# Head sums in two VectorE steps and a ScalarE copy, with token loads and weight splits in another order

## The edit

Five things change; the computation stays the same.

1. `head_sum`: ScalarE copies the low-half product out of PSUM (`copy_by_low`); VectorE adds it to the high-half product over all 128 partitions, and then adds the two halves of partitions. Before, VectorE made one copy and three additions.
2. Heads with odd e: `k_scale` stands ahead of the scan's second half (and of `weigh`), and `k_low` ahead of `weigh`.
3. Tail: `head_sum(14)` stands ahead of `weights_low(15)` instead of behind it.
4. Prologue: the second token pair is loaded and split in two halves too, `first_values` takes the first four channel blocks as two pairs, each by halves of the tokens, and q units 0 to 2 follow blocks 4 to 6; q3 moves behind the sum of squares.
5. Feed-forward start: `split_hi(FFN0 + 4)` alone stands ahead of the squares of `x2`, 5 and 6 follow them; VectorE splits unit 4 ahead of the mean, then 5 and 6; in chunk 0 two units instead of three are split ahead of the hidden half, and four behind it (VectorE split five there).

```
         def x_piece(i):
-            kt, toks = (i // 2, slice(i % 2 * HALF, (i % 2 + 1) * HALF)) if i < 4 else (i - 2, slice(0, SEQ))
+            pair, j = divmod(i, 4)
+            kt, toks = (2 * pair + j % 2, cols(j // 2)) if i < 8 else (i - 4, slice(0, SEQ))
...
             sp.dma_start(raw[:, 0, v_cols(1)], units[0, :, v_cols(1)]).then_inc(raw_in[0], 16)
-            load_x(1, every, x_pair[1])
+            load_x(1, slice(0, NT // 2), x_pair[1])
+            load_x(1, slice(NT // 2, NT), x_late[1])
             load_unit(INDEX["v", 0, 1])
...
             square(0)
-            square(1)
             tokens_high(4)
             tokens_high(5)
+            square(1)
+            tokens_high(6)
+            tokens_high(7)
             square(2)
...
+            def copy_by_low(e):
+                act.wait_ge(av_done, e + 1)
+                if e:
+                    act.wait_ge(o_add, e)
+                nc.scalar.activation(o_of_lo[:, :], OB[e % 2][:, P:2 * P], ACT.Copy).then_inc(o_copied, 1)
...
                 p, h = divmod(e, 2)
+                if e % QUARTER >= 2:
+                    copy_by_low(e - 2)
                 sigmoids(e)
...
                 if e % QUARTER == QUARTER - 1:
+                    copy_by_low(e - 1)
                     weights_high(e)
+                    copy_by_low(e)
...
+            copy_by_low(HEADS - 4)
             weights_high(HEADS - 3)
             sigmoids(HEADS - 2)
+            copy_by_low(HEADS - 3)
             sigmoids(HEADS - 1)
             weights_high(HEADS - 2)
             split_hi(FFN0)
+            copy_by_low(HEADS - 2)
             weights_high(HEADS - 1)
             split_hi(FFN0 + 1)
+            copy_by_low(HEADS - 1)
             split_hi(FFN0 + 2)
...
-            for n in range(FFN0 + 4, FFN0 + 7):
-                split_hi(n)
+            split_hi(FFN0 + 4)
             for c in range(2):
                 act.wait_ge(x2_done, c + 1)
...
-            split_hi(FFN0 + 7)
-            n = FFN0 + 8
+            for n in range(FFN0 + 5, FFN0 + 7):
+                split_hi(n)
+            n = FFN0 + 7
...
-                for m in range(n, min(n + 3, end)):
+                near, far = (2, 6) if f == 0 else (3, 6)
+                for m in range(n, min(n + near, end)):
                     split_hi(m)
...
-                dve.wait_ge(av_done, e + 1)
-                nc.vector.tensor_copy(o_of_lo[:, :], b[:, P:2 * P]).then_inc(o_add, 1)
-                dve.wait_ge(o_add, 3 * e + 1)
-                nc.vector.tensor_tensor(o_part[OWN[h], :], b[OTHER[h], 0:P], o_of_lo[OTHER[h], :], ALU.add).then_inc(o_add, 1)
-                nc.vector.tensor_tensor(oT[OWN[h], p, :], b[OWN[h], 0:P], o_of_lo[OWN[h], :], ALU.add).then_inc(o_add, 1)
-                dve.wait_ge(o_add, 3 * e + 3)
-                nc.vector.tensor_tensor(oT[OWN[h], p, :], oT[OWN[h], p, :], o_part[OWN[h], :],
-                                        ALU.add).then_inc(o_done, 1)
+                dve.wait_ge(o_copied, e + 1)
+                nc.vector.tensor_tensor(o_part[:, :], b[:, 0:P], o_of_lo[:, :], ALU.add).then_inc(o_add, 1)
+                dve.wait_ge(o_add, e + 1)
+                nc.vector.tensor_tensor(oT[OWN[h], p, :], o_part[OWN[h], :], o_part[OTHER[h], :], ALU.add).then_inc(o_done, 1)
+                dve.wait_ge(o_done, e + 1)
...
                 if e % QUARTER:
                     weights_low(e - 1)
+                if h:
+                    k_scale(p + 1, h)
                 if not h or e == 1:
                     scan(e, 0)
                 scan(e, 1)
-                k_scale(p + 1, h)
-                weigh(e)
                 if h:
                     k_low(p + 1, h)
+                else:
+                    k_scale(p + 1, h)
+                weigh(e)
...
             head_sum(HEADS - 3)
+            head_sum(HEADS - 2)
             weights_low(HEADS - 1)
-            head_sum(HEADS - 2)
             head_sum(HEADS - 1)
...
-            n = FFN0 + 6
+            split_lo(FFN0 + 4)
             mean_of_halves(NORM_X2, 1)
-            split_lo(FFN0 + 4)
             split_lo(FFN0 + 5)
+            split_lo(FFN0 + 6)
+            n = FFN0 + 7
...
-                later = n + (6 if f else 8)
-                for m in range(min(n + 3, end), min(later, end)):
+                for m in range(min(n + near, end), min(n + far, end)):
                     split_lo(m)
...
-            for kt in range(KT):
+            for pair in range(2):
+                for half in (range(0, 4), range(4, NT)):
+                    for kt in range(2 * pair, 2 * pair + 2):
+                        first_values(kt, half)
+            for kt in range(4, KT):
                 first_values(kt)
-                if 3 <= kt < KT - 1:
-                    q_unit(kt - 3)
+                if kt < KT - 1:
+                    q_unit(kt - 4)
             pe.wait_ge(sq_added, KT - 1)
...
-            for kt in range(4, KT):
+            for kt in range(3, KT):
                 q_unit(kt)
```

More of the change, by code:

```diff
@@ L202, in encoder_rows @@
         x_pair = [sem(f"x_pair{i}") for i in range(KT // 2)]
-        x_late = sem("x_late")
+        x_late = [sem(f"x_late{i}") for i in range(2)]
         table_ready = sem("table_ready")
@@ L250, in encoder_rows @@
         av_done = sem("av_done")
+        o_copied = sem("o_copied")
         o_add = sem("o_add")
@@ L326, in x_arrived @@
         def x_arrived(i):
-            kt = x_piece(i)[0]
-            return (x_late if i < 4 and i % 2 else x_pair[kt // 2]), 16
+            pair = x_piece(i)[0] // 2
+            return (x_late[pair] if i < 8 and i % 4 >= 2 else x_pair[pair]), 16
         def x_steps(kt, t):
-            return 2 * kt + t // 4 + 1 if kt < 2 else kt + 3
+            return 4 * (kt // 2) + t // 4 * 2 + kt % 2 + 1 if kt < 4 else kt + 5
         def v_cols(j):
@@ L381, in _ @@
             sp.dma_start(raw[:, 0, v_cols(0)], units[0, :, v_cols(0)]).then_inc(v_first, 16)
-            load_x(0, slice(NT // 2, NT), x_late)
+            load_x(0, slice(NT // 2, NT), x_late[0])
             sp.dma_start(raw[:, 0, v_cols(1)], units[0, :, v_cols(1)]).then_inc(raw_in[0], 16)
-            load_x(1, every, x_pair[1])
+            load_x(1, slice(0, NT // 2), x_pair[1])
+            load_x(1, slice(NT // 2, NT), x_late[1])
             load_unit(INDEX["v", 0, 1])
@@ L432, in square @@
             def square(kt):
-                act.wait_ge(*x_arrived(2 * kt if kt < 2 else kt + 2))
-                if kt < 2:
-                    act.wait_ge(x_late, 16)
+                act.wait_ge(x_pair[kt // 2], 16)
+                if kt < 4:
+                    act.wait_ge(x_late[kt // 2], 16)
                 if kt >= 2:
@@ L465, in _ @@
             square(3)
-            tokens_high(6)
+            tokens_high(8)
             split_hi(INDEX["q", 0])
-            tokens_high(7)
+            tokens_high(9)
             square(4)
             split_hi(INDEX["q", 1])
-            tokens_high(8)
+            tokens_high(10)
             square(5)
             split_hi(INDEX["q", 2])
-            tokens_high(9)
+            tokens_high(11)
             square(6)
@@ L586, in _ @@
                 nc.scalar.activation(hidT_hi[:, f % 2, :, :], four(TB[f % 2][:, 0:CHUNK]), ACT.Copy).then_inc(h_hi, 1)
-                for m in range(min(n + 3, end), min(n + 6, end)):
+                for m in range(min(n + near, end), min(n + far, end)):
                     split_hi(m)
-                n = min(n + 6, end)
+                n = min(n + far, end)
             for c in range(2):
@@ L686, in _ @@
             values_low(1)
-            add_square(1)
             tokens_low(4)
             tokens_low(5)
+            add_square(1)
+            tokens_low(6)
+            tokens_low(7)
             add_square(2)
@@ L693, in _ @@
             add_square(3)
-            tokens_low(6)
+            tokens_low(8)
             split_lo(INDEX["q", 0])
-            tokens_low(7)
+            tokens_low(9)
             add_square(4)
             split_lo(INDEX["q", 1])
-            tokens_low(8)
+            tokens_low(10)
             add_square(5)
             split_lo(INDEX["q", 2])
-            tokens_low(9)
+            tokens_low(11)
             add_square(6)
@@ L862, in _ @@
                                         hidT_hi[:, f % 2, :, :].bitcast(F32), ALU.subtract).then_inc(h_lo, 1)
-                later = n + (6 if f else 8)
-                for m in range(min(n + 3, end), min(later, end)):
+                for m in range(min(n + near, end), min(n + far, end)):
                     split_lo(m)
-                n = min(later, end)
+                n = min(n + far, end)
             dve.wait_ge(gain_out_in, 16)
@@ L909, in v_tile, with first_values @@
                 mm.then_inc(v_full, 1)
-            def first_values(kt):
+            def first_values(kt, tiles=range(NT)):
                 u, i = divmod(kt, VKT)
@@ L917, in first_values @@
                 w = slice(i * VW, (i + 1) * VW)
```

(2 more changed lines are left out.)

## The program it belongs to

```
def rmsnorm(x, g):
    return x * rsqrt(mean(x * x) + 1e-6) * g

def stick_breaking_mixer(h, w_qkv, w_o):           # per head, z = q.k / 8, strictly causal
    log_stay = where(before, log_sigmoid(-z), 0)
    log_pass = reverse_cumsum(log_stay) - log_stay
    a = where(before, exp(log_sigmoid(z) + log_pass), 0)
    return concat_heads(a @ v) @ w_o

x = x + rmsnorm(stick_breaking_mixer(rmsnorm(x, g1), w_qkv, w_o), g2)
x = x + rmsnorm((silu(h @ w_g) * (h @ w_u)) @ w_d, g4)        # h = rmsnorm(x, g3)
```

## Baseline

| | |
|---|---|
| time, median of three | 380.13 us (380.0 to 382.03) |
| the profiled execution's own time | 380.14 us |
| its span, slowest core (core 5) | 378.3 us (cores 377.4 to 378.3) |
| mean granted TensorE clock, by core | 0.992 to 0.999 |
| VectorE busy | 292.6 us, 77% |
| ScalarE busy | 207.5 us, 55% |
| units loaded in the feed-forward | 66 of 512 KB |

### Its profile

One profiled execution on the slowest core, in us unless ns is written; L12 is line 12 of the kernel. 1 busy time (PEld: TensorE's weight loads), 2 busy tenths in 40 slices (PEclk: granted clock), 3 DMA queues, 4 the chain that ended last, 5 costly groups with the idle time before them and its releaser, 6 DMA issues.

```text
span 378.3 us, 5352 instructions; the slowest of 8 cores (377.4 to 378.3 us)
## 1 busy us (share of the span) xinstructions
PE 360.2 (95%) x2055; PEld 304.9 (81%) x2055; DVE 292.6 (77%) x430; ACT 207.5 (55%) x316; POOL 11.7 (3%) x20
## 2 busy tenths in 40 slices
PE   7799999989999999999999999999989899999993
PEld 3788988878999878999878999866668688888882
DVE  1789477799961799861798851789879999999973
ACT  3877374855241665241665231554579666777751
POOL 4000202000000000000000000000010000000000
PEclk9999999999999999999999999999999999999999
DMA  6994551112021011021011010789999999999901
GB/s 193 311 299 165 181 133 57 44 28 96 0 61 52 29 45 41 0 67 47 30 39 45 0 57 0 232 268 317 288 336 352 339 327 311 343 345 348 301 10 55
DMA packets 19609, 58.54 MB, mean 155 GB/s; under 512 B 1920, under 2 KB 6272, under 8 KB 19584
## 3 DMA queue, kind: packets, MB, share of 16 engines
q1 hardware_dynamic: 19296, 57.68, 47.0%
q10 hardware_dynamic: 288, 0.53, 0.5%
HBM read 57.68 MB, written 0.52 MB: 154 GB/s over the span
## 4 chain that ended last, share of the span: by engine, by line
PE 50%; issue 25%; DVE 13%; DMA 4%; ACT 4%; SPq 3%; POOL 1%; POOLq 0%; DVEq 0%; ACTq 0%
PE bank L885 13%; PE bank L887 13%; PE bank L886 13%; DMA raw<-in_units 4%; DVE stay L750 4%; PE bank L1016 3%; DVE AT L741 2%; PE bank L1028 2%; DVE kk L734 2%; PE bank L1002 2%; SPq L377 2%; PE bank L1003 1%; ACT kk L503 1%; ACT w_hi L417 1%; ACT AT L518 1%
## 5 line engine op out<-in xcount | busy, mean ns | idle before, releaser
L885 PE MATMUL bank<-w_hi,hnT_hi 128*128 128x256 f32 (+1 forms) x208 | 61.2, 294 | 1.9 <-DVE w_lo L634 1.4
L886 PE MATMUL bank<-w_lo,hnT_hi 128*128 128x256 f32 (+1 forms) x208 | 60.6, 291 | 0.0
L887 PE MATMUL bank<-w_hi,hnT_lo 128*128 128x256 f32 (+1 forms) x208 | 60.6, 291 | 0.0
L885 PE MATMUL bank<-hnT_hi,w_hi 128*128 128x512 f32 x128 | 51.0, 398 | 0.0
L634 DVE TENSOR_TENSOR w_lo_f<-raw_f,w_hi 128x1024 fp32r<-128x1024 f32 x42 | 49.1, 1219 | 1.6 <-ACT w_hi L417 1.6
L750 DVE TENSOR_TENSOR_SCAN stay<-stay,diag_one 128x512 f32<-128x512 f32 x32 | 40.0, 1251 | 13.0 <-ACT A L511 11.8
L887 PE MATMUL bank<-hnT_hi,w_lo 128*128 128x512 f32 x128 | 50.1, 391 | 0.0
L886 PE MATMUL bank<-hnT_lo,w_hi 128*128 128x512 f32 x128 | 49.9, 390 | 0.0
L503 ACT ACTIVATE kk<-k_tmp 64x512 fp32r<-64x512 f32 x32 | 20.2, 632 | 41.5 <-DVE k_tmp L679 41.2
L417 ACT ACTIVATE w_hi<-raw_f 128x1024 fp32r<-128x1024 f32 x42 | 41.7, 1054 | 1.0 <-PE bank L887 0.9
L885 PEld LDWEIGHTS bank<-w_hi,hnT_hi 128*128 128x128 f32 x208 | 39.8, 191 | 3.1 <-DVE w_lo L634 1.8
(11 more groups left out here) (123 smaller groups left out, 712.8 us busy)
## 6 DMA issues: line engine op xcount, KB each, us to landing
raw_f<-in_units SPq DMA_DIRECT2D x42, 512.0 KB, 13.4
raw<-in_units SPq DMA_DIRECT2D x39, 512.0 KB, 5.3
raw_e<-in_units SPq DMA_DIRECT2D x14, 512.0 KB, 14.9
x_in<-in_xT SPq DMA_DIRECT2D x3, 1024.0 KB, 14.5
x_in<-in_xT SPq DMA_DIRECT2D x2, 512.0 KB, 6.2
raw_h<-in_units SPq DMA_DIRECT2D x2, 512.0 KB, 6.9
raw<-in_units SPq DMA_DIRECT2D x2, 256.0 KB, 6.3
g_post<-in_mix_post SPq DMA_DIRECT2D x1, 512.0 KB, 4.4
```

The lines of the kernel that those rows point to most:

```text
L885: nc.tensor.matmul(dst, a_hi_, b_hi, start=start, stop=False)
L886: nc.tensor.matmul(dst, a_hi_, b_lo, start=False, stop=False)
L887: return nc.tensor.matmul(dst, a_lo_, b_hi, start=False, stop=stop)
```

## Measured

The kernel now needs 1.1% less time.

The changed kernel takes 376.11 us (median of 4 runs, 375.41 to 376.44) against 380.28 for the kernel before (380.0 to 382.03): a ratio of 0.9886, 95% interval 0.9867 to 0.9905. The forecast was 373.9. The profiled execution took 375.41 with a span of 373.6 on core 5, against 380.14 and 378.3. In several experiments whole groups of cores ran at a lower clock throughout, so parts of a kernel are compared on undisturbed cores alone.

A forecast was written before the change was run, and what follows sets the result against it. TensorE, busy 95% of the span, was taken as the bound, its stalls caused by VectorE's order. The terms -1.2 - 1.9 - 0.75 - 0.72 + 1.0 - 2.6 = -6.2 gave 373.9 us; own range 372.4 to 375.0, wider 371.9 to 377.8.

The forecast's parts named there:

- -1.9, -0.75 and -0.72: Heads, first three quarters: TensorE's waits for keys go, saving 1.9, 0.75 and 0.72 us.
- the order does the work: Odd heads: the shorter sum alone would move little; VectorE's new order removes the waits, 1.39 us in head 1.
- +1.0 us (bounds 0.5 and 1.5): Tail: `weigh` of head 13 ends later, TensorE stands 1.5 us longer, of which 1.0 is counted as loss.
- -1.2: Prologue: token halves remove waits for block 2, q0 and q1; keys start 1.2 us earlier, bounds 0 and 2.2.
- The moved stall: Prologue: the wait moves to block 4, some 2 us long, as pair 2 still arrives at 19.83; start 22.44 at earliest.
- 24.49 and 1.0: Prologue, block 4 to keys: 24.49 us of TensorE work plus 1.0 of stall at q5.
- the forecast's 48.0: End of the prologue: keys start at about 48.0 instead of 49.19.
- The q5 stall: Prologue: q5 shares q3's slot, q3 now comes behind the sums, so TensorE stalls 1.0 us before q5.
- -2.6: Feed-forward start: unit 4 split ahead of the mean removes three waits, 2.6 us; bounds 0 and 2.6.
- the rival: Feed-forward: loads set the pace and the 2.6 us are lost, giving 376.5 us; chance 0.13.
- The wider range: Whole kernel: 371.9 to 377.8 us, from all waits gone without tail cost to loads and prologue both lost.
- lost loads and a lost prologue: Feed-forward and prologue gains both fail, 377.7 us; singly 376.5 and 375.1, chance 0.13 each.

The follow-up runs named there:

- e6: Kernel before with only VectorE's order in the odd heads changed, head 13 too, old sum kept; no comparable time, heads stage 193.73 against 196.07.
- e5: Kernel before with the head sum alone changed (two VectorE instructions and a ScalarE copy), every order as it was; 381.59 us in one run, no ratio.
- e1: Changed kernel with head 13 alone back in the old order; ratio to the kernel before 0.9865, 374.43 and 375.67 us in two runs.
- e4: Changed kernel with head 13 in the old order and q unit 3 ahead of the norm sums; ratio to the kernel before 0.9796, 371.5 to 373.06 us.
- e8: Kernel before with only the prologue changed (second token pair by halves, q3 behind the norm sums); ratio 1.006 (0.9971 to 1.0149), no verdict.
- e3: Changed kernel with q unit 3 ahead of the norm sums again; ratio to the kernel before 0.9886, 375.43 to 376.39 us.
- e7: Kernel before with only the order of weight splits at the feed-forward's start changed; 380.37 us in one run, no ratio.
- e11: The kernel of e4 run again, on a third chip, as base for two other kernels; 374.55 us in one run.
- e10: The kernel of e4 with the sum of head 14 behind the last weights, as in the kernel before; 374.23 us.

## Review

### Why the prediction was near, and where it missed

**Heads: right in size and place.** Forecast -1.9, -0.75 and -0.72, -3.37 in all. Measured by the starts of the same matmuls on core 5: -1.72, -0.83 and -0.93, of which 0.13 is a further wait for `k_tmp` in the third quarter that the sum left out. In the median over the cores it is 196.07 to 192.74, -3.33. That "the order does the work" holds: e6 has 2.34 of it and e5 0.45. But 0.54 is there only with both, when the shorter sum keeps the weights and `A` in time. The durations assumed for the new forms held: ScalarE's copy 278 ns, VectorE's additions 287 and 286.

```profile
L529 ACT ACTIVATE o_of_lo<-bank 128x128 f32<-128x128 f32 x16 | 4.4, 278 | 16.8 <-PE bank L1054 16.5
```

```profile
L784 DVE TENSOR_TENSOR o_part<-bank,o_of_lo 128x128 f32<-128x128 f32 x16 | 4.6, 287 | 10.2 <-ACT o_of_lo L529 10.1
...
L786 DVE TENSOR_TENSOR oT<-o_part 64x128 f32<-64x128 f32 x16 | 4.6, 286 | 0.5
```

**Tail: the mis-sized term.** "+1.0 us (bounds 0.5 and 1.5)" is what cores 2, 3, 4 and 6 paid: TensorE 1.66 later at the transposes, against 1.5 forecast, less what the shorter sums and the scores gave back (0.4 in e1, which has no such stall: 27.2 against 27.6). The step that failed is the price of the stall: it was taken as the idle time alone. On the other four cores the work behind it ran at half clock, 1.5 to 1.6 more, and the time is that of the slowest core, which in the profile is one of them. That is as much as the whole miss of the profiled execution (375.41 against 373.9). No trace shows the other 0.7, up to the median of 376.11.

**Prologue: -1.2 was -0.7, and 0 on another chip.** The moved stall came where the text put it: on seven cores block 4 waits 1.2 to 2.1 until 21.5 to 22.3 (forecast: some 2, until 22.4 at the earliest), and q5 waits 1.1 (forecast 1.0). The path behind them was right too: six of these cores take 25.7 to 25.8 from block 4 to the keys, where the sum has 24.49 and 1.0. What was wrong was to take one core's arrivals for all. The wait of 2.05 for block 2, which the halves remove, was core 5's alone; the other seven cores of the kernel before waited 0.9 there at most. In the median their keys moved from 48.5 to 47.9: the forecast's 48.0 came, but from an earlier start. And the stall of block 4 was priced like that of the tail, as idle time alone, while a core that loses its clock behind it pays 1.5 more. In the profiles of e1 to e4 it is such a core that ended last, and on e8's chip three of the four cores that can be compared lost the whole gain by it. The q5 stall, which e3 prices at 1.3, is paid by every core of the changed kernel.

**Feed-forward: -2.6 was -3.1.** All three waits went, and the second and third were worth 0.3 and 0.2 more than their idle time and the 0.16: TensorE's starts moved by 1.03, 1.22 and 0.89 at chunks 0, 1 and 2, against 1.02, 0.90 and 0.70. The forecast called this the term most likely to break, through the loads. It held in the changed kernel, but e7 and e11 show that the rival is real.

In e7 the trace of core 5 has DMA at a share of 1.00 and 334 GB/s from 280 to 300 while ScalarE waits for loads. The Trainium skill (DMA: Bandwidth & Descriptors, Specifications) has about 358 GB/s as a core's limit of HBM. The traces lie under it: with eight cores loading, the highest rate from 283 to 300 in the changed kernel and e1 is 352 (e1, core 6).

The forecast's own range, 372.4 to 375.0, missed by 1.1 us, since none of its bounds held a price for the clock. (The bounds that it names, for the tail and for q5, add up to 372.4 to 374.4.) The wider range held 376.11, but its upper part stood for lost loads and a lost prologue; that the clock's price fell inside it is luck.

### What to carry to other kernels

Price a stall of TensorE by what runs behind it as well as by its idle time: look at the granted clock of the stretch behind it on every core, not on one, and at every stall of that kind, not only the one that a forecast names. A change that helps the median core may leave the time alone when another stretch makes cores uneven; repair the spread first, or both together, as e4 did. An edit that fits a loop body must be looked at in the last pass of the loop, where the cover that made it free (here a key tile for head 15) is missing.

### What the runs showed of the hardware

A wait of 2.12 us on TensorE, after work at full clock, lowered the granted clock behind it on four cores of eight in the changed kernel and on five in e3, not all the same ones. With the wait filled by transposes no core lost the clock there. Behind block 4's wait (1.87 and 2.58 us on e1's cores 0 and 3) it fell as well, on one or two cores of eight in most of these kernels and on six in e10. The Trainium skill (TensorE: Matmul & The Clock Gate, HAM oscillation — how this bites in real kernels) describes waits for loads after which the array is throttled again and the next work starts slow. The trace agrees, here for waits on VectorE, with 0.43 for 0.23 a matmul, and adds that the same wait in the same kernel does so on some cores only.
